# Output norm of the recurrent mixer: head variances summed to 16 rows, one root for them, spread back by products

## The chip, the cores and the metric

The kernel runs on one core of a Trainium2 chip. Its time is the device time of one execution in microseconds (us), lower being better; three executions of the kernel before had a median of 2326.71 us (2325.25 to 2373.94). Engines are called as in the profile: PE is TensorE's matmul side and PEld its weight loads, DVE is VectorE, ACT is ScalarE, POOL is GpSimd, SP is SyncE, which issues the weight DMAs.

## The reference, cut to what matters

The whole program is two transformer blocks on 512 tokens of 1024 features. The change touches the end of one mixer of the second block, which has 16 heads of 64 features:

```python
def rwkv7_mixer(z, mu, w0, w2, a0, a2, g2, k_k, k_a, r_k, lnx_w, lnx_b):
    ...
    g = jax.nn.sigmoid(zg) @ g2
    ...
    y = rwkv7_scan(hd(r), hd(decay), hd(k), hd(v), -kk, kk * a_h)
    mean = jnp.mean(y, axis=-1, keepdims=True)
    var = jnp.mean(jnp.square(y - mean), axis=-1, keepdims=True)
    y = ((y - mean) * lax.rsqrt(var + LNX_EPS)).reshape(B, S, R_WIDTH)
    y = y * lnx_w.astype(jnp.float32) + lnx_b.astype(jnp.float32)
    bonus = jnp.sum(hd(r) * hd(k) * r_k, axis=-1, keepdims=True) * hd(v)
    out = (y + bonus.reshape(B, S, R_WIDTH).astype(jnp.float32)) * g.astype(jnp.float32)
    return out.astype(z.dtype)
```

So each of the 16 heads has a mean and a variance per token, that is 16 x 512 values of each, and every element of y is scaled by the inverse root of its head's variance, then by a gain, shifted, added to the bonus and multiplied by the gate g.

## The kernel before, in words

Features lie on the 128 partitions and the 512 tokens along the free axis. The 1024 features of y are eight tiles of 128 x 512, each holding a pair of heads (p is the pair). Every engine runs the stages in one written order; stages are classes with one method for each engine (`tensor`, `scalar`, `vector`, `gpsimd`), and an engine does its part of one stage wholly before its part of the next. Semaphores alone tie the engines together.

The order around the change is: the scan (`RwkvScan`), `Begin` (splits the first weight unit of the gated projection into a high and a low part, L275 on ACT and L281 on DVE), `SplitTiles` for `gate_input` (L724: ACT copies eight tiles of the stage input to a high part; L728: POOL makes the low parts), then the changed stage `RwkvOutput`, `TableRows` (a few small operations, L1610 to L1621, and three POOL DMAs), `SplitTiles` for `rwkv_y` (L724 on ACT for the high parts of the norm's result; L728 on POOL for even and on DVE for odd tiles' low parts), and `Gated`, which runs sixteen projections of 24 products, in turn one of `gate_input` (its Tanh is L1833) and one of `rwkv_y`. The second projection of `Gated` is the first reader of the norm's result.

`RwkvOutput` before, by pair p:

- PE: a product with the block-diagonal matrix `head_mean` gives the head means on all 128 rows (L2427); after ACT's Square another such product gives the variances, again on 128 rows, so each head's value is repeated 64 times (L2432). Then eight gate products of two matmuls each, one with 128 and one with 32 contracted rows (L2438, L2439).
- DVE: subtracts the mean (L2462); adds the epsilon and stores the variance (L2466); then for each half of four pairs, on 128 x 2048 elements, three operations of a Newton step (L2474 to L2476), and for each pair in it three operations: gain and root (L2479), shift and bonus (L2480), gate (L2483).
- ACT: Square (L2448), then for each half Ln (L2452) and Exp (L2453) on 128 x 2048.

PSUM has eight banks. Three (`NA`) are the "acc" banks and five (`NX`) the "aux" banks; products that take a number t in one of these rings use bank t modulo 3 or 5. Before a product, `open_acc` or `open_aux` makes PE wait until the holder of the same bank, three (or five) numbers earlier, has been read out (`acc_drained`, `aux_drained`). The gate product of a pair is read out by L2483, the last of the pair's three DVE operations.

Weights stream through a ring of four 128 x 1024 units, filled by SP in order (L984). The two units of the gate products are released when the eighth gate product is done.

The stage `RwkvInputs` earlier in the same mixer already sums squares of pairs to 16 rows with a matrix `pick` (L1947), takes one root of 16 x 512 (L1995, L1996 on ACT, L2073 to L2075 on DVE) and spreads it with a matrix `spread`. Both matrices lie in the arena and are built there.

Of the kernel before, what the change touches and what calls it, by code (L numbers as in the profile page):

```python
# [23 lines left out]
ACT = mybir.ActivationFunctionType  # L24
ALU = mybir.AluOpType
AX = mybir.AxisListType

P = 128
S = 512
D = 1024  # L30
DT_ = D // P
NT = S // P
HD = 64
# [4 lines left out]
CH = 64  # L38
# [8 lines left out]
LNX_EPS = 64e-5  # L47
# [4 lines left out]
NA, NX = 3, 5  # L52
UNIT = 1024
BUCKETS = 32
EXP_TANH, LN_EXP = 0, 6
# [77 lines left out]
class Core:  # L133


    def __init__(self, nc, ctx):
        self.nc, self.ctx = nc, ctx
        self.units = []
        self.split = []
        self.n_used = 0  # L140
        self.n_acc = 0
        self.n_aux = 0
        self.count = {}
        self.stages = []
# [168 lines left out]
def row(ap):  # L313
    return ap.rearrange("p a b -> p (a b)")


class Stage:
# [7 lines left out]
    def tensor(self, pe):  # L325
        pass

    def vector(self, dve):
        pass

    def scalar(self, act):
        pass
# [2068 lines left out]
class RwkvOutput(Stage):  # L2401

    def __init__(self, k, scan, zg, zg_ready, y, bonus, var, guess, root):
        super().__init__(k)
        self.scan, self.zg, self.zg_ready, self.y, self.bonus = scan, zg, zg_ready, y, bonus
        self.var, self.guess, self.root = var, guess, root
        self.mt, self.vt = [], []
        for p in range(9):  # L2410
            if p < 8:
                self.mt.append(k.take_acc())
            if p:
                self.vt.append(k.take_acc())
        self.gt = [k.take_acc() for _ in range(8)]
        self.us = [k.take_unit(self.gt[-1]), k.take_unit(self.gt[-1])]
        self.sq0 = k.reserve("square", 8)
        self.guess_ready = k.sem("rwkv_guess_ready")
        self.var_ready = k.sem("rwkv_var_ready")

    def tensor(self, pe):
        k = self.k
        self.scan.wait_y(pe)
        for p in range(9):
            if p < 8:
                k.open_acc(pe, self.mt[p])
                pe.matmul(k.acc(self.mt[p]), k.const("head_mean"), self.y[:, p, :], start=True, stop=True).then_inc(  # L2427
                    k.acc_full, 1)
            if p:
                k.open_acc(pe, self.vt[p - 1])  # L2430
                pe.wait_ge(k.square_ready, self.sq0 + p)
                pe.matmul(k.acc(self.vt[p - 1]), k.const("head_mean"), k.square[:, (p - 1) % 4, :], start=True,  # L2432
                          stop=True).then_inc(k.acc_full, 1)
        pe.wait_ge(self.zg_ready, 2)
        w = [k.weights(pe, u) for u in self.us]
        for p in range(8):
            k.open_acc(pe, self.gt[p])
            pe.matmul(k.acc(self.gt[p]), w[0][:, p * P:(p + 1) * P], self.zg[:, 0, :], start=True, stop=False)  # L2438
            pe.matmul(k.acc(self.gt[p]), w[1][0:32, p * P:(p + 1) * P], self.zg[0:32, 1, :], start=False,  # L2439
                      stop=True).then_inc(k.acc_full, 1)  # L2440

    def scalar(self, act):
        k = self.k
        for p in range(8):
            k.wait_acc_drained(act, self.mt[p])
            if p >= 4:
                k.wait_acc_full(act, self.vt[p - 4])
            act.activation(k.square[:, p % 4, :], self.y[:, p, :], ACT.Square).then_inc(k.square_ready, 1)  # L2448
        for half in range(2):
            ps = slice(4 * half, 4 * half + 4)  # L2450
            act.wait_ge(self.var_ready, 4 * half + 4)
            k.after_act(act, act.activation(row(self.guess[:, ps]), row(self.var[:, ps]), ACT.Ln))  # L2452
            act.activation(row(self.guess[:, ps]), row(self.guess[:, ps]), ACT.Exp, scale=-0.5).then_inc(  # L2453
                self.guess_ready, 1)

    def vector(self, dve):
        k = self.k
        for p in range(9):
            if p < 8:
                y, t = self.y[:, p, :], self.mt[p]  # L2460
                k.wait_acc_full(dve, t)
                dve.tensor_tensor(y, y, k.acc(t), ALU.subtract).then_inc(k.acc_drained[t % NA], 1)  # L2462
            if p:
                t = self.vt[p - 1]
                k.wait_acc_full(dve, t)
                k.after_dve(dve, dve.tensor_scalar(self.var[:, p - 1, :], k.acc(t), LNX_EPS, None, ALU.add))  # L2466
                dve.nop().then_inc(self.var_ready, 1)
                dve.nop().then_inc(k.acc_drained[t % NA], 1)
        for half in range(2):
            ps = slice(4 * half, 4 * half + 4)  # L2470
            g, r, v = row(self.guess[:, ps]), row(self.root[:, ps]), row(self.var[:, ps])
            dve.wait_ge(self.guess_ready, half + 1)

            k.after_dve(dve, dve.tensor_tensor(r, g, g, ALU.mult))  # L2474
            k.after_dve(dve, dve.scalar_tensor_tensor(r, r, -0.5, v, ALU.mult, ALU.mult))
            k.after_dve(dve, dve.scalar_tensor_tensor(r, r, 1.5, g, ALU.add, ALU.mult))  # L2476
            for p in range(4 * half, 4 * half + 4):
                y = self.y[:, p, :]
                k.after_dve(dve, dve.scalar_tensor_tensor(y, y, k.vec("lnx_w", p), self.root[:, p, :], ALU.mult, ALU.mult))  # L2479
                k.after_dve(dve, dve.scalar_tensor_tensor(y, y, k.vec("lnx_b", p), self.bonus[:, p, :], ALU.add, ALU.add))  # L2480
                t = self.gt[p]
                k.wait_acc_full(dve, t)
                dve.tensor_tensor(y, y, k.acc(t), ALU.mult).then_inc(k.acc_drained[t % NA], 1)  # L2483

    def wait_out(self, eng, c):
        self.k.wait_acc_drained(eng, self.gt[c])
# [272 lines left out]
def build(nc, x, consts, vecs, weights, bucket, rel, rel_last, mem, lora_in, out):  # L2759
    with ExitStack() as ctx:  # L2760
        k = Core(nc, ctx)
# [31 lines left out]
        def view(at, shape, parts=P):  # L2793
            n = int(np.prod(shape))
            assert at + n <= ARENA, (at, shape)
            a = arena[0:parts, at:at + n]
            if len(shape) == 1:
                return a
            if len(shape) == 2:
                return a.rearrange("p (a b) -> p a b", b=shape[1])  # L2800
            return a.rearrange("p (a b c) -> p a b c", b=shape[1], c=shape[2])
# [17 lines left out]
        sums = view(20544, [2, 16 + S])  # L2819
# [18 lines left out]
        for p in range(H1 // 2):  # L2838
            ready = [lambda pe, p=p: k.wait_acc_drained(pe, pq.ts[p]),
                     lambda pe, p=p: k.wait_acc_drained(pe, pq.ts[4 + p]),  # L2840
                     lambda pe, p=p: k.wait_acc_drained(pe, pv.ts[p])]
            if p == 0:
                ready.append(lambda pe: pe.wait_ge(al.ready, H1))
            pairs.append(HeadPair(qk[:, p, :], qk[:, 4 + p, :],
                                  lambda j, e, p=p: v1[:, j, p * P + e * HD:p * P + (e + 1) * HD],
                                  lambda e, p=p: alibi[:, 2 * p + e, :], ready=ready))
# [35 lines left out]
        rr, kk, vv, aa, bb = (view(free + 4096 * i, [DT_, S]) for i in range(5))  # L2882
        zwa, zg, end = view(28672, [S]), view(29184, [2, S]), view(30208, [DT_, NCH])
        tail = 30272
# [3 lines left out]
        tmp = {}  # L2888
# [4 lines left out]
        for at, (name, n) in zip((38464, 38472, 38480, 38488, 38496), (("w0h", 8), ("a0h", 8), ("kah", 8), ("kac", 8), ("mu1", 27))):  # L2893
            tmp[name] = view(at, [n])
        inp = RwkvInputs(k, xs4, (rr, kk, vv), zwa, zg, aa, bb, end, lora, tmp, lambda e: n4.wait_dst(e, 7),
                         save_xn.wait_done, after=pd)
        inp.lora_loaded = load_lora.wait_done


        place = [view(S * i, [DT_, CH]) for i in range(8)] + [view(tail + S * i, [DT_, CH]) for i in range(15)]  # L2900
        place += [k.square[:, i, :].rearrange("p (a b) -> p a b", b=CH) for i in range(4)]
        names = ("x32", "x32", "x64", "x64", "rbt", "rbt", "d2", "d4", "d2t", "me0", "me1", "ml0", "ml1", "an", "q",
                 "akt", "mn", "g", "vn", "bn", "kn", "rkt", "rkk", "d", "dt")
# [3 lines left out]
        for n, shared in (("d8", "d"), ("d4t", "dt"), ("wt", "akt"), ("u", "mn"), ("sa", "g")):  # L2907
# [5 lines left out]
        scan = RwkvScan(k, inp, sbuf, ra)  # L2913
# [1 line left out]
        xs6 = SplitTiles(k, "gate_input", xn, view_r("gate_input_hi", 0, [DT_, S]),  # L2915
                         view_r("gate_input_lo", 24576, [DT_, S]),
                         lambda e, j: (scan.wait_end(e), load_xn.wait_done(e)), alone=True)
        outp = RwkvOutput(k, scan, zg, inp.zg_ready, rr, vv, aa, kk,
                          view(30272, [DT_, S]))
        merged = aa  # L2920
        tanh = view(34944, [2, S])
        tab, hot_in = view(36100, [3, HQ], parts=BUCKETS + 1), view(36200, [1024], parts=BUCKETS + 1)
# [13 lines left out]
        gate = view(32704, [NT, 48])  # L2936
# [31 lines left out]
        spread = Spread(k, kraw, kd, [nk[0].wait_dst, nk[1].wait_dst])  # L2968
# [4 lines left out]
        for pair in range(DT_):  # L2973
            g = pair // 2
# [24 lines left out]
        def add_half(i):  # L2999
            def vector(dve, t):  # L3000
                if i == 0:
# [22 lines left out]
                      n=N_MEM)  # L3024
# [170 lines left out]
```

## Time and profile before

| | us |
|---|---|
| median of three runs | 2326.71 |
| the profiled execution's own time | 2326.36 |
| its span | 2324.5 |
| PE busy in the span | 2181.3 (94%) |
| DVE busy | 1079.6 (46%) |
| ACT busy | 822.5 (35%) |
| POOL busy | 327.7 (14%) |
| chain that ended last | PE 86%, DVE 5%, ACT 4% |

The span is what the trace covers; the execution's own time is 1.86 us longer. Times of rows are counted from the span's start. The stage `RwkvOutput` lies between about 1043.8 and 1103.1 us, and the first product that reads its result starts at 1113.2. PEclk in a row of a stretch is the granted TensorE clock as a share of 2.4 GHz: 1.00 is that level and 0.50 the lower level of 1.2 GHz.

### The profile page before, as it was taken

How to read it: one execution, taken by the hardware profiler on the slowest of the kernel's cores; microseconds unless marked ns; L12 is line 12 of the kernel's file. 1: busy time of each engine (PE TensorE's matmuls, PEld its weight loads, DVE VectorE, ACT ScalarE, POOL GpSimd, SP SyncE). 2: the span in 40 equal slices, each digit the busy share in tenths (PEclk: the TensorE clock that was granted, in tenths of full speed). 3: DMA queues.
4: the chain of work that ended last, by engine and by line, in shares of the span. 5: the costliest groups of instructions: out<-in, count | busy, mean ns of one | idle time of the engine just before them, and what ended most of it. 6: DMA issues, size and time to landing. Idle time of an engine off the chain costs nothing.

```text
span 2324.5 us, 37479 instructions
## 1 busy us (share of the span) xinstructions
PE 2181.3 (94%) x16098; PEld 1672.8 (72%) x16098; DVE 1079.6 (46%) x1755; ACT 822.5 (35%) x1384; POOL 327.7 (14%) x404
## 2 busy tenths in 40 slices
PE   7989999998899899997998899988989889999999
PEld 6857888886566799992776565546769657888887
DVE  4265444444445544437325344554343445666522
ACT  3164323222355323333236135653233334222221
POOL 1441000001114200001100014652120001000000
PEclk9999999998999999997999889999989989999999
DMA  4112322222322100000244321002324102222222
GB/s 166 61 45 91 99 92 96 95 91 73 129 76 79 65 4 4 4 3 15 97 131 145 130 80 39 1 1 73 136 73 146 63 18 91 96 95 91 95 91 86
DMA packets 47844, 178.21 MB, mean 77 GB/s; under 512 B 5391, under 2 KB 5903, under 8 KB 46912
## 3 DMA queue, kind: packets, MB, share of 16 engines
q1 hardware_dynamic: 43488, 154.12, 19.9%
q0 software_dynamic: 4192, 21.70, 3.0%
q8 instruction: 128, 2.10, 0.4%
q14 instruction: 36, 0.29, 0.0%
HBM read 166.30 MB, written 10.55 MB: 76 GB/s over the span
## 4 chain that ended last, share of the span: by engine, by line
PE 86%; DVE 5%; ACT 4%; issue 2%; POOL 1%; DMA 1%; SPq 0%; DVEq 0%; ACTq 0%; POOLq 0%
PE ps L295 19%; PE ps L296 18%; PE ps L300 18%; PE ps L2171 9%; PE ps L682 4%; PE ps L1412 2%; PE ps L1160 2%; PE ps L2184 2%; PE ps L1144 1%; PE ps L671 1%; PE ps L1113 1%; ACT arena L1255 1%; DVE arena L1216 1%; PE ps L2539 1%; DVE arena L1200 1%
## 5 line engine op out<-in xcount | busy, mean ns | idle before, releaser
L281 DVE TENSOR_TENSOR w_lo<-wring,w_hi 128x1024 fp32r<-128x1024 f32 (+1 forms) x243 | 304.9, 1256 | 289.6 <-ACT w_hi L275 289.3
L275 ACT ACTIVATE w_hi<-wring 128x1024 fp32r<-128x1024 f32 (+1 forms) x243 | 254.0, 1046 | 520.6 <-PE ps L300 516.9
L2171 PE MATMUL ps<-arena 64*64 64x64 f32 x4096 | 135.2, 218 | 5.5 <-issue 4.4
L295 PE MATMUL ps<-ffn_input_hi,w_hi 128*128 128x512 f32 x352 | 139.5, 396 | 0.0
L296 PE MATMUL ps<-ffn_input_hi,w_lo 128*128 128x512 f32 x352 | 139.1, 395 | 0.0
L2171 PEld LDWEIGHTS ps<-arena 64*64 64x64 f32 x4096 | 129.8, 135 | 7.7 <-issue 5.8
L2271 ACT ACTIVATE arena<-ps 128x512 f32<-128x512 f32 x120 | 71.6, 597 | 178.0 <-PE ps L2171 178.0
L1302 POOL TENSOR_TENSOR arena<-arena 128x512 f32<-128x512 f32 (+3 forms) x160 | 111.3, 719 | 39.6 <-DVE arena L1208 34.6
L295 PE MATMUL ps<-mlp_input_hi,w_hi 128*128 128x512 f32 x256 | 101.6, 397 | 0.0
L295 PE MATMUL ps<-mlp_hi,w_hi 128*128 128x512 f32 x256 | 101.2, 395 | 0.0
L296 PE MATMUL ps<-mlp_hi,w_lo 128*128 128x512 f32 x256 | 101.2, 395 | 0.0
L296 PE MATMUL ps<-mlp_input_hi,w_lo 128*128 128x512 f32 x256 | 101.2, 395 | 0.0
L1255 ACT ACTIVATE arena<-arena 128x512 f32<-128x512 f32 (+3 forms) x160 | 88.2, 552 | 29.7 <-DVE arena L1200 29.6
L682 PEld LDWEIGHTS ps<-wring,arena 128*128 128x128 f32 x832 | 95.4, 195 | 1.1 <-issue 1.0
L682 PE MATMUL ps<-wring,arena 128*128 128x128 f32 (+1 forms) x832 | 95.4, 278 | 0.0
L295 PE MATMUL ps<-mixer_input_hi,w_hi 128*128 128x512 f32 (+1 forms) x216 | 89.8, 416 | 5.9 <-ACT mixer_input_hi L724 5.9
L300 PE MATMUL ps<-ffn_input_lo,w_hi 128*128 128x512 f32 x352 | 89.1, 395 | 0.0
L295 PE MATMUL ps<-gate_input_hi,w_hi 128*128 128x512 f32 x192 | 80.0, 416 | 8.7 <-DVE w_lo L281 7.2
L296 PE MATMUL ps<-mixer_input_hi,w_lo 128*128 128x512 f32 (+1 forms) x216 | 86.8, 402 | 0.0
L296 PE MATMUL ps<-gate_input_hi,w_lo 128*128 128x512 f32 x192 | 78.3, 408 | 0.0
L295 PEld LDWEIGHTS ps<-ffn_input_hi,w_hi 128*128 128x128 f32 x352 | 66.1, 188 | 16.3 <-issue 0.3
L300 PEld LDWEIGHTS ps<-ffn_input_lo,w_hi 128*128 128x128 f32 x352 | 66.1, 188 | 16.2
(389 smaller groups left out, 4426.3 us busy)
## 6 DMA issues: line engine op xcount, KB each, us to landing
wring<-weights SPq DMA_DIRECT2D x276, 512.0 KB, 3.3
bias_wide_scratch<-bias_line_scratch POOLq DMA_DIRECT2D x1, 4096.0 KB, 25.9
arena<-bias_wide_scratch POOLq DMA_DIRECT2D x1, 4096.0 KB, 17.1
wring<-weights SPq DMA_DIRECT2D x8, 384.0 KB, 2.9
arena<-x_t SPq DMA_DIRECT2D x4, 512.0 KB, 7.5
x_scratch<-arena POOLq DMA_DIRECT2D x1, 2048.0 KB, 7.8
xn_scratch<-arena POOLq DMA_DIRECT2D x1, 2048.0 KB, 6.5
arena<-xn_scratch POOLq DMA_DIRECT2D x1, 2048.0 KB, 8.6
```

The costliest lines, as they stand in the source:

```text
L275: act.activation(self.w_hi[:, m % SPLIT, 0:n], self.wring[:, g % RING, 0:n], ACT.Copy).then_inc(self.w_hi_ready, 1)
L281: dve.tensor_tensor(self.w_lo[:, m % SPLIT, 0:n], self.wring[:, g % RING, 0:n], self.w_hi[:, m % SPLIT, 0:n].bitcast(F32), ALU.subtract).t ...
L295: pe.matmul(out, hi[:, c, :], src.hi[:, at + c, :], start=(at + c == 0), stop=False)
L296: pe.matmul(out, lo[:, c, :], src.hi[:, at + c, :], start=False, stop=False)
L300: mm = pe.matmul(out, hi[:, c, :], src.lo[:, at + c, :], start=False, stop=(last and c == kc - 1))
L682: mm = pe.matmul(k.acc(t)[:, b * self.m:(b + 1) * self.m], self.src(c)[:, b * P:(b + 1) * P], w[:, c, :], start=(c == 0), stop=(c == total ...
L1160: mm = pe.matmul(out[e * HD:(e + 1) * HD, j * P:S], h.values(j, e), self.b.pt[e][:, COL[j]:COL[j] + S - j * P], start=(h.first and h.compr ...
L1255: ins = act.activation(seg, seg, ACT.Exp, bias=b.negmax[:, u % 2, c], scale=-1.0, accum_out=b.sum[:, u % 2, c])
L1302: pool.tensor_tensor(seg, seg, inv[:, e:e + 1].to_broadcast([P, P * (i + 1)]), ALU.mult).then_inc(self.scaled, 1)
L1412: mm = pe.matmul(k.acc(t)[:, 0:self.n], w[:, c, :], self.src(c), start=(c == 0), stop=(c == DT_ - 1))
L2171: mm = pe.matmul(cut(out, p, e), cut(lhs, p, e), right, start=(i == 0), stop=(i == len(terms) - 1))
L2271: act.activation(dst, k.aux(t).rearrange("p (a b) -> p a b", b=CH), ACT.Copy).then_inc(k.aux_drained[t % NX], 1)
```

## The change

Head variances are now summed to 16 rows, one for each head, in one aux bank: eight products of M = 16 columns with `pick` add up into it. Ln, Exp and the Newton step run once on 16 x 512. The root is spread back to 128 rows by eight products of 16 contracted rows with `spread`, each into an aux bank, which DVE reads in place of the stored root. Pair 0 to 2's gate products are issued before the first spread product, and each further one (pair p+3) right behind the spread product of pair p. A hand-written load of the table set with Ln and Exp stands before ACT's first Square. The arrays `var`, `guess` and `root` are no longer used; the scan's temporaries take 14 instead of 15 places in the arena's tail, so that `spread` survives the scan.

```diff
     def tensor(self, pe):
         k = self.k
         self.scan.wait_y(pe)
-        for p in range(9):
...
-                pe.matmul(k.acc(self.vt[p - 1]), k.const("head_mean"), k.square[:, (p - 1) % 4, :], start=True,
-                          stop=True).then_inc(k.acc_full, 1)
+        k.open_aux(pe, self.vt)
+
+        def sums(p):
+            pe.wait_ge(k.square_ready, self.sq0 + p + 1)
+            pe.matmul(k.aux(self.vt)[0:16, :], self.pick[:, p, :], k.square[:, p % 4, :], start=(p == 0),
+                      stop=(p == 7)).then_inc(self.square_summed if p < 7 else k.aux_full, 1)
+
+        for p in range(8):
+            k.open_acc(pe, self.mt[p])
+            pe.matmul(k.acc(self.mt[p]), k.const("head_mean"), self.y[:, p, :], start=True, stop=True).then_inc(
+                k.acc_full, 1)
+            if p >= 2:
+                sums(p - 2)
+        sums(6)
+        sums(7)
         pe.wait_ge(self.zg_ready, 2)
-        w = [k.weights(pe, u) for u in self.us]
+        for p in range(3):
+            self.gate(pe, p)
         for p in range(8):
...
+            if p == 0:
+                pe.wait_ge(self.normed, 1)
+            k.open_aux(pe, self.nt[p])
+            pe.matmul(k.aux(self.nt[p]), self.spread[:, p, :], k.root[0:16, :], start=True, stop=True).then_inc(k.aux_full, 1)
+            if p + 3 < 8:
+                self.gate(pe, p + 3)
 
     def scalar(self, act):
         k = self.k
+        k.act_tables(act, LN_EXP)
         for p in range(8):
             k.wait_acc_drained(act, self.mt[p])
             if p >= 4:
-                k.wait_acc_full(act, self.vt[p - 4])
+                act.wait_ge(self.square_summed, p - 3)
             act.activation(k.square[:, p % 4, :], self.y[:, p, :], ACT.Square).then_inc(k.square_ready, 1)
...
+        k.wait_aux_drained(act, self.vt)
+        y = k.root_y[0:16, :]
+        k.after_act(act, act.activation(y, k.root_in[0:16, :], ACT.Ln))
+        act.activation(y, y, ACT.Exp, scale=-0.5).then_inc(k.root_ready, 1)
 
     def vector(self, dve):
...
+        k.wait_aux_full(dve, self.vt)
+        dve.tensor_scalar(k.root_in[0:16, :], k.aux(self.vt)[0:16, :], 1.0 / HD, LNX_EPS, ALU.mult, ALU.add).then_inc(
+            k.aux_drained[self.vt % NX], 1)
+        dve.wait_ge(k.root_ready, self.root0 + 1)
+        g, r, m = k.root_y[0:16, :], k.root[0:16, :], k.root_in[0:16, :]
+        k.after_dve(dve, dve.tensor_tensor(r, g, g, ALU.mult))
+        k.after_dve(dve, dve.scalar_tensor_tensor(r, r, -0.5, m, ALU.mult, ALU.mult))
+        dve.scalar_tensor_tensor(r, r, 1.5, g, ALU.add, ALU.mult).then_inc(self.normed, 1)
+        for p in range(8):
+            y, n, t = self.y[:, p, :], self.nt[p], self.gt[p]
+            k.wait_aux_full(dve, n)
+            dve.scalar_tensor_tensor(y, y, k.vec("lnx_w", p), k.aux(n), ALU.mult, ALU.mult).then_inc(
+                k.aux_drained[n % NX], 1)
+            k.wait_aux_drained(dve, n)
+            k.after_dve(dve, dve.scalar_tensor_tensor(y, y, k.vec("lnx_b", p), self.bonus[:, p, :], ALU.add, ALU.add))
+            k.wait_acc_full(dve, t)
+            dve.tensor_tensor(y, y, k.acc(t), ALU.mult).then_inc(k.acc_drained[t % NA], 1)
```

`gate(pe, p)` is the pair of matmuls of L2438 and L2439 behind `open_acc`, as before.

## Rows read from the trace of the kernel before

**Rows 1.** The chain of waits, 1043 to 1114 us: start us, us, what.
```profile
1052.32 1.71 PE ps L2427 x2
...
1057.50 0.86 PE ps L2427 x2
...
1065.21 1.28 ACT L2452
...
1080.23 0.70 DVE arena L2483
1080.97 2.08 PE ps L2438 x2
...
1109.53 3.71 issue
1113.23 0.47 PE ps L295
```

**Rows 2.** Groups by line, 1044 to 1104 us: xcount, busy us, mean ns, idle before.
```profile
L2474 DVE TENSOR_TENSOR arena<-arena 128x2048 f32<-128x2048 f32 x2 | 4.6, 2288 | 4.5 <-ACT arena L2453 4.5
L2453 ACT ACTIVATE arena<-arena 128x2048 f32<-128x2048 f32 x2 | 3.8, 1910 | 0.0
L2466 DVE TENSOR_SCALAR arena<-ps 128x512 f32<-128x512 f32 x8 | 5.5, 691 | 7.6 <-PE ps L2432 7.2
```

**Rows 3.** Timeline of PE: start us, us, engine, line, operation, count, idle before and releaser.
```profile
1050.28 2.04 PE L2432 MATMUL ps<-square,consts_sb 128*128 128x512 f32 x2 [4.50 <-ACT square L2448]
...
1060.90 1.02 PE L2427 MATMUL ps<-arena,consts_sb 128*128 128x512 f32 x2
...
1068.28 1.13 PE L2438 MATMUL ps<-arena,wring 128*128 128x512 f32 x2
...
1070.38 1.12 PE L2438 MATMUL ps<-arena,wring 128*128 128x512 f32 x2
1071.44 1.12 PE L2439 MATMUL ps<-arena,wring 32*128 32x512 f32 x2
...
1084.97 2.08 PE L2438 MATMUL ps<-arena,wring 128*128 128x512 f32 x2
```

**Rows 4.** Timeline of DVE, same columns.
```profile
1062.04 0.69 DVE L2462 TENSOR_TENSOR arena<-arena,ps 128x512 f32<-128x512 f32 x1 [0.24 <-PE ps L2427]
...
1078.65 0.75 DVE L2479 SCALAR_TENSOR_TENSOR arena<-arena,vecs_sb 128x512 f32<-128x512 f32 x1
1080.83 0.74 DVE L2479 SCALAR_TENSOR_TENSOR arena<-arena,vecs_sb 128x512 f32<-128x512 f32 x1
...
1102.40 0.69 DVE L2483 TENSOR_TENSOR arena<-arena,ps 128x512 f32<-128x512 f32 x1
```

**Rows 5.** Stretches of PE: from:to, length, busy us (count), granted clock, DMA.
```profile
1050.00:1055.00 5.00, 4.72 (x6) 0.50 0.00 0
1056.00:1062.00 6.00, 6.00 (x15) 1.00 0.10 23
1066.00:1072.00 6.00, 6.00 (x14) 1.00 0.01 3
1081.00:1101.00 20.00, 20.00 (x20) 0.50 0.00 0
1865.00:1868.00 3.00, 0.95 (x5) 1.00 0.00 0
1868.00:1871.00 3.00, 2.73 (x9) 0.51 0.00 0
```

**Rows 6.** Timelines of PE, ACT and DVE in `RwkvInputs`, whose root has 16 rows.
```profile
659.77 1.03 PE L1947 MATMUL ps<-square,arena 128*16 128x512 f32 x2
660.74 0.50 PE L295 MATMUL ps<-mixer_input_hi,w_hi 128*128 128x512 f32 x1
...
666.07 0.63 ACT L1996 ACTIVATE root_y<-root_y 16x512 f32<-16x512 f32 x1
666.74 0.68 DVE L2073 TENSOR_TENSOR root<-root_y 16x512 f32<-16x512 f32 x1 [4.46 <-ACT root_y L1996]
```

More of the change, by code:

```diff
@@ L2401, with __init__, gate @@
 class RwkvOutput(Stage):
-    def __init__(self, k, scan, zg, zg_ready, y, bonus, var, guess, root):
+    def __init__(self, k, scan, zg, zg_ready, y, bonus, pick, spread):
         super().__init__(k)
-        self.scan, self.zg, self.zg_ready, self.y, self.bonus = scan, zg, zg_ready, y, bonus
-        self.var, self.guess, self.root = var, guess, root
-        self.mt, self.vt = [], []
-        for p in range(9):
[L2411 to L2414, printed above, removed]
+        self.scan, self.zg, self.zg_ready, self.y, self.bonus, self.pick, self.spread = (
+            scan, zg, zg_ready, y, bonus, pick, spread)
+        self.mt = [k.take_acc() for _ in range(8)]
         self.gt = [k.take_acc() for _ in range(8)]
         self.us = [k.take_unit(self.gt[-1]), k.take_unit(self.gt[-1])]
+        self.vt = k.take_aux()
+        self.nt = [k.take_aux() for _ in range(8)]
         self.sq0 = k.reserve("square", 8)
-        self.guess_ready = k.sem("rwkv_guess_ready")
-        self.var_ready = k.sem("rwkv_var_ready")
+        self.root0 = k.reserve("root", 1)
+        self.square_summed = k.sem("rwkv_square_summed")
+        self.normed = k.sem("rwkv_root_ready")
+    def gate(self, pe, p):
+        k = self.k
+        w = [k.weights(pe, u) for u in self.us]
+        k.open_acc(pe, self.gt[p])
+        pe.matmul(k.acc(self.gt[p]), w[0][:, p * P:(p + 1) * P], self.zg[:, 0, :], start=True, stop=False)
+        pe.matmul(k.acc(self.gt[p]), w[1][0:32, p * P:(p + 1) * P], self.zg[0:32, 1, :], start=False,
+                  stop=True).then_inc(k.acc_full, 1)
     def tensor(self, pe):
@@ L2423, in tensor @@
         self.scan.wait_y(pe)
[L2424 to L2431, printed above, removed]
-                pe.matmul(k.acc(self.vt[p - 1]), k.const("head_mean"), k.square[:, (p - 1) % 4, :], start=True,
-                          stop=True).then_inc(k.acc_full, 1)
+        k.open_aux(pe, self.vt)
[11 more added lines that the diff above has]
+        sums(7)
         pe.wait_ge(self.zg_ready, 2)
-        w = [k.weights(pe, u) for u in self.us]
+        for p in range(3):
+            self.gate(pe, p)
         for p in range(8):
[L2437 to L2440, printed above, removed]
+            if p == 0:
[4 more added lines that the diff above has]
+                self.gate(pe, p + 3)
     def scalar(self, act):
         k = self.k
+        k.act_tables(act, LN_EXP)
         for p in range(8):
@@ L2446, in scalar @@
             if p >= 4:
-                k.wait_acc_full(act, self.vt[p - 4])
+                act.wait_ge(self.square_summed, p - 3)
             act.activation(k.square[:, p % 4, :], self.y[:, p, :], ACT.Square).then_inc(k.square_ready, 1)
[L2449 to L2454, printed above, removed]
+        k.wait_aux_drained(act, self.vt)
@@ L2456, in vector @@
+        y = k.root_y[0:16, :]
+        k.after_act(act, act.activation(y, k.root_in[0:16, :], ACT.Ln))
+        act.activation(y, y, ACT.Exp, scale=-0.5).then_inc(k.root_ready, 1)
     def vector(self, dve):
         k = self.k
[L2458 to L2483, printed above, removed]
+        for p in range(8):
+            y, t = self.y[:, p, :], self.mt[p]
+            k.wait_acc_full(dve, t)
+            dve.tensor_tensor(y, y, k.acc(t), ALU.subtract).then_inc(k.acc_drained[t % NA], 1)
@@ new lines, in vector @@
+        for p in range(8):
+            y, n, t = self.y[:, p, :], self.nt[p], self.gt[p]
[4 more added lines that the diff above has]
+            k.after_dve(dve, dve.scalar_tensor_tensor(y, y, k.vec("lnx_b", p), self.bonus[:, p, :], ALU.add, ALU.add))
+            k.wait_acc_full(dve, t)
+            dve.tensor_tensor(y, y, k.acc(t), ALU.mult).then_inc(k.acc_drained[t % NA], 1)
@@ L2897, in build @@
         inp.lora_loaded = load_lora.wait_done
-        place = [view(S * i, [DT_, CH]) for i in range(8)] + [view(tail + S * i, [DT_, CH]) for i in range(15)]
+        place = [view(S * i, [DT_, CH]) for i in range(8)] + [view(tail + S * i, [DT_, CH]) for i in range(14)]
         place += [k.square[:, i, :].rearrange("p (a b) -> p a b", b=CH) for i in range(4)]
@@ L2917, in build @@
                          lambda e, j: (scan.wait_end(e), load_xn.wait_done(e)), alone=True)
-        outp = RwkvOutput(k, scan, zg, inp.zg_ready, rr, vv, aa, kk,
-                          view(30272, [DT_, S]))
+        outp = RwkvOutput(k, scan, zg, inp.zg_ready, rr, vv, tmp["pick"], tmp["spread"])
         merged = aa
```

## The prediction

> **What bounds the kernel now.** I read the page first: PE is busy 94% of the span and carries 86% of the chain that ended last. The change touches one stage of some 60 us, so I went there. The chain of waits shows that here PE is not the bound alone. It runs through the variance products, then ACT's table loads, Ln and Exp, then DVE's Newton step and first pair, then PE's five remaining gate products, of which the first waits for DVE [rows 1]. The timeline of PE shows the pace of each product at two levels of the clock [rows 3], the stretches show when each level was granted [rows 5], and the timeline of DVE shows that it ends at 1102.40 + 0.69 = 1103.09 [rows 4]. The first reader of the result starts at 1113.23, behind 3.71 us in which PE has nothing to do [rows 1]. So what sets the end of this stage is DVE's last operation: behind it come ACT's high parts, DVE's four low parts and one L281, 1113.23 - 1103.09 = 10.14 us in all. I follow DVE's last operation and carry those 10.14 us along.
>
> **What goes.** Six Newton operations and the four Ln and Exp on 128x2048, 2.29 and 1.91 us each, with the four table loads before them (1.28 each), and eight L2466 of 0.69 us [rows 1, 2]. That looks like over 20 us of DVE's and ACT's work. It is no gain by itself: what counts is what DVE then waits for.
>
> **Front part.** The hand-written load (1.28 us by the automatic one in [rows 1]) stands ahead of the first Square, on the path; the first variance product was at 1050.28 [rows 3], so the first sum starts at 1051.56. The Trainium skill (ScalarE: Activation LUTs, section What ACT_TABLE_LOAD costs) adds a drain of some 1.38 us to each load; by it this term and every later time would be 1.4 us more. Behind it PE runs 13 products (five means, eight sums) without a gap, since DVE's and ACT's share of a pair (0.1 + 0.69 + 0.63) fits under the four products between a mean and its sum (two at the end). A product took 1.71 us at the lower clock and 0.86 at the upper, 0.88 with its gap [rows 1]; a sum to 16 columns took 0.97 (659.77 to 660.74) [rows 6]. If the clock returns as before, between 1055 and 1056 [rows 5], two and a half products are slow, and the sums are complete at 1065.1, about 1.2 us earlier than now. Root: DVE reads (0.12 + 0.69), ACT's two operations of 0.63 and DVE's three of 0.7 follow, 4.3 us, so the root is ready at 1069.4. PE meanwhile does gate products 0 to 2 at 2.10 us each (1068.28 to 1070.38), until 1071.4; the first spread product ends at 1072.3 (0.9; no row shows 16 contracted rows; the bounds are 0.86 and 1.05, the pace of the 32-row product [rows 3]). Three pairs "ahead" are nothing new: before, PE also had finished three gate products (the last at 1071.44 + 1.12) when it stopped for a bank [rows 3].
>
> **The middle, where it is decided.** DVE's three operations of a pair take 1080.23 + 0.69 - 1078.65 = 2.27 us, and its pace with nothing to wait for is 2.18 (1078.65 to 1080.83) [rows 1, 4]. But PE's order is spread p, gate p+3, spread p+1. Gate p+3 takes the acc bank of gate p (three banks), and that bank is free only after DVE's last operation on pair p. Behind gate p+3, on the same queue, stands spread p+1, without which DVE cannot start pair p+1. So for p = 0 to 4 both engines take turns: 0.12 from a product's end to DVE (1061.92 to 1062.04), 2.27 on DVE, 0.05 back to PE (1080.92 to 1080.97), the gate product, the spread product. With the upper clock a turn is 0.12 + 2.27 + 0.05 + 2.10 + 0.90 = 5.4 us; with the lower one the gate product takes 4.00 (1080.97 to 1084.97) and the spread product 1.71 to 2.00: 8.15 to 8.44, I take 8.3 [rows 1, 3, 4]. Before, DVE waited for nothing between pairs, because the stored root was there and gate products ran beside it.
>
> **Which clock.** PE would be idle 2.4 us and busy 3.0 us of each turn. The nearest stretch is 1865 to 1871: after 0.95 us of products in 3 us, a gap that ended at 1868.27, the level was 1.00 and then 0.50 [rows 5]. And the same gate products, once at the lower level, did not leave it in 20 us without a gap (1081 to 1101), although they held the upper one from 1066 to 1072 [rows 5]. So I take it that the clock falls in the first turn and does not come back. The Trainium skill (TensorE: Matmul & The Clock Gate, section Why this matters for your kernels) warns only of idle gaps longer than the one of these turns, and has the clock back after a few us of steady matmuls; by it all turns would take 5.4 us, which is the second rival below, and both of the trace's stretches speak against it.
>
> **The sum.** Turn 1 half at each level, 6.9; turns 2 to 5 at 8.3, 33.2. The sixth spread product ends at 1072.3 + 6.9 + 33.2 = 1112.4. Then DVE has its last three pairs alone, 0.12 + 2.27 + 2 x 2.18 = 6.7, and ends at 1119.1, against 1103.1: +16.0 us.
>
> **Costed at nothing.** The Tanh of `Gated` needs a new table load, 1.28 us on ACT, since the Ln set is now in place; it lies behind L275 for the first reader's weights and its own product, whose next reader is a projection away. Without that cover it costs 1.28. The first projection of `Gated` follows PE's last spread product (about 1115.8) with some 8.5 to 10.3 us, ending by 1126.1, before 1119.1 + 10.1 = 1129.2. SP's queue holds the next weight loads until the last gate product, which moves about 10 us while their readers move 16. POOL's queue keeps its order. Moving the scan's temporaries changes no instruction.
>
> The profiled execution took 2326.36; 2342.4 after. The median of the runs lies 0.35 above it: **2342.7**.
>
> **Rivals.**
> 1. The clock does not return in the front part: no row shows full products in turn with 16-column ones at the lower level. Then 13 x 1.71 = 22.2 to 1073.8, gates 12.0 to 1085.8, spread 1.7 to 1087.5, five turns 41.5, 6.7: 1135.7, +32.6, 2359.3. With 2.0 for each sum it is 2362. For it: gate products stayed at the lower level for 20 us [rows 5]; against: each second one of those matmuls contracted 32 rows, and the sums contract 128.
> 2. The clock holds all through: 1072.3 + 27.0 + 6.7 = 1106.0, +2.9, 2329.6. For it: gate products with their 32-row halves held the upper level from 1066 to 1072 [rows 5], and a turn's gap is shorter than any behind which this stage lost it. Each turn before the fall takes 2.9 off the forecast.
> 3. Faster: the bank does not bind, that is, spread products keep ahead of DVE. DVE would run its eight pairs at 2.18 from 1072.4, ending at 1089.9, -13.2: 2313.5. It decides as soon as a turn takes less than (1103.1 - 6.7 - 1072.3) / 5 = 4.8 us. Against it stands the written order; even the upper clock's turn is 5.4.
>
> **How the numbers follow.** Forecast 0.55 (its own range, from falling in the third turn to falling at once plus the drain: 2336 to 2346), rival 1 0.2, rival 2 0.17, rival 3 0.05, something unseen 0.03. The range reaches from rival 2 to rival 1, 2329 to 2362, and leaves out rival 3 and the unseen. Two per cent, about what a measurement of this kernel can tell from no change, is 46.5 us, and the whole stage lasts some 60. None of the cases goes there; I leave 0.03 for slower, if the lower clock spreads into the following stages, and 0.01 for faster.
>
> **What would show it.** In the trace after: sums complete near 1065; the first spread product ends near 1072; for pairs 0 to 4 DVE idles before the gain operation until a spread product, and PE before the gate product until DVE's last operation, about 2.4 us each time; PEclk 0.50 from the first or second turn; DVE's last operation of the stage near 1119 and the first `rwkv_y` product near 1129. I am wrong if DVE runs its pairs back to back, if PEclk stays 1.00 in the turns, or if it is still 0.50 at 1060.

## The result

The changed kernel took 2343.97 us (median of four, 2342.78 to 2346.13) against 2326.75 before (median of four), a ratio of 1.0077 with a 95% interval of 1.006 to 1.0095: 17 us slower. The forecast was 2342.7, +16.0. One execution of the kernel before, 2373.94, was in a slower state and is left out of the ratio.

In the profiled execution the span grew from 2324.5 to 2341.0 us. DVE's busy time fell from 1079.6 to 1062.9 and ACT's from 822.5 to 813.5: the saved work is real, and the kernel is slower. Where the time went is read from the changed stage. First the timeline of PE of the changed kernel (start us, us, engine, line, operation, count, idle before and its releaser). L2442 are means, L2437 sums to 16 columns, L2426 and L2427 the gate product's two matmuls, L2455 the spread product:

```profile
1051.47 1.73 PE L2437 MATMUL ps<-square,arena 128*16 128x512 f32 x2 [4.98 <-ACT square L2466]
...
1058.12 1.13 PE L2442 MATMUL ps<-arena,consts_sb 128*128 128x512 f32 x2
...
1062.15 1.13 PE L2442 MATMUL ps<-arena,consts_sb 128*128 128x512 f32 x2
1063.21 2.75 PE L2437 MATMUL ps<-square,arena 128*16 128x512 f32 x6
...
1072.12 1.02 PE L2455 MATMUL ps<-root,arena 16*128 16x512 f32 x2
1075.58 2.05 PE L2426 MATMUL ps<-arena,wring 128*128 128x512 f32 x2 [2.44 <-DVE arena L2494]
1077.56 2.07 PE L2427 MATMUL ps<-arena,wring 32*128 32x512 f32 x2
1079.43 1.91 PE L2455 MATMUL ps<-root,arena 16*128 16x512 f32 x2
1083.78 2.04 PE L2426 MATMUL ps<-arena,wring 128*128 128x512 f32 x2 [2.44 <-DVE arena L2494]
```

The timeline of DVE in the same kernel; L2489, L2492 and L2494 are the three operations of a pair:

```profile
1073.18 0.75 DVE L2489 SCALAR_TENSOR_TENSOR arena<-arena,vecs_sb,ps 128x512 f32<-128x512 f32 x1 [3.05 <-PE ps L2455]
...
1081.37 0.75 DVE L2489 SCALAR_TENSOR_TENSOR arena<-arena,vecs_sb,ps 128x512 f32<-128x512 f32 x1 [5.94 <-PE ps L2455]
...
1114.15 0.75 DVE L2489 SCALAR_TENSOR_TENSOR arena<-arena,vecs_sb,ps 128x512 f32<-128x512 f32 x1 [5.94 <-PE ps L2455]
...
1120.05 0.69 DVE L2494 TENSOR_TENSOR arena<-arena,ps 128x512 f32<-128x512 f32 x1
```

The two releasers name each other: PE's gate matmul waits 2.44 us for DVE's last operation of a pair, DVE's first operation of the next pair waits 5.94 us for PE's spread product. That happens five times, in turns of 8.19 us (1073.18 to 1081.37, and (1114.15 - 1073.18) / 5). DVE ends at 1120.74, against 1103.09 [rows 4]. The stretches of PE (from:to, length, busy us, count, granted clock) show at which level the turns ran:

```profile
1056.00:1062.00 6.00, 6.00 (x13) 1.00 0.07 23
1066.00:1072.00 6.00, 6.00 (x12) 1.00 0.00 0
1077.00:1118.00 41.00, 31.24 (x34) 0.50 0.10 38
```

### The profile page after: what moved, and what is told of

It is laid out like the page before. It is cut to its first block, busy times and chain, and to the rows that moved or that the text cites. A ratio compares the mean times of both kernels' runs of the same rounds, so it can differ in the third digit from the quotient of the medians.

```text
span 2341.0 us, 37481 instructions
## 1 busy us (share of the span) xinstructions
PE 2191.7 (94%) x16114; PEld 1673.5 (71%) x16114; DVE 1062.9 (45%) x1745; ACT 813.5 (35%) x1380; POOL 327.4 (14%) x404
## 4 chain that ended last, share of the span: by engine, by line
PE 86%; DVE 5%; ACT 4%; issue 2%; POOL 2%; DMA 1%; SPq 0%; DVEq 0%; ACTq 0%; POOLq 0%
PE ps L295 19%; PE ps L296 18%; PE ps L300 18%; PE ps L2171 8%; PE ps L682 4%; PE ps L1412 2%; PE ps L1160 2%; PE ps L2184 2%; PE ps L1144 1%; PE ps L671 1%; PE ps L1113 1%; ACT arena L1255 1%; DVE arena L1216 1%; PE ps L2550 1%; DVE arena L1200 1%
## 5 line engine op out<-in xcount | busy, mean ns | idle before, releaser
L296 PEld LDWEIGHTS ps<-ffn_input_hi,w_lo 128*128 128x128 f32 x352 | 66.1, 188 | 16.1 <-issue 0.2
```

The lines of the kernel that those rows point to most:

```text
L296: pe.matmul(out, lo[:, c, :], src.hi[:, at + c, :], start=False, stop=False)
```

## The experiments

Times are medians, each with its ratio to the kernel before on the same chip (whose medians there were 2325.2 to 2326.5). To compare traces I use the stretch from the start of the first spread product to the end of DVE's last operation, since the stage starts at different times (its first mean product between 1042.40 and 1045.76): in the changed kernel 1072.12 to 1120.74, 48.6 us.

### Is it the order? One, two and four pairs ahead

```diff
-            pe.matmul(k.aux(self.nt[p]), self.spread[:, p, :], k.root[0:16, :], ...)
-            if p + 3 < 8:
-                self.gate(pe, p + 3)
+        for p in range(8 + n):                      # n = 1, 2 or 4
+            if p < 8:
+                pe.matmul(k.aux(self.nt[p]), self.spread[:, p, :], k.root[0:16, :], ...)
+            if 0 <= p - n < 5:
+                self.gate(pe, p - n + 3)
```

One ahead: 

> The changed kernel with the spread products one pair ahead only (0, 1, gate 3, 2, gate 4, ...). Theory A: PE's gate and spread product per turn now set the pace, 3.0 us at the upper clock (2318 us in all) or 5.7 to 5.8 us at the lower (2332 us). Theory B: 2343 to 2345.

Two ahead: 

> The changed kernel with three spread products before gate product 3, gate products as they were. If the order is all that matters, 2313 us. If the 32-row matmuls matter too, PEclk falls to 0.50 within the gate products and stays there, five turns of 5.7 us: 2326 to 2332.

Four ahead: 

> The changed kernel with five spread products (pairs 0 to 4) issued before gate product 3, and then gate and spread products in turn. Theory A (the order makes PE and DVE take turns, and the gap takes the clock down): DVE runs its eight pairs back to back at 2.18 us; if PEclk stays 1.00 DVE's last operation is at about 1091 us and the kernel takes 2314 us; if PEclk falls during the five small products, PE's five gate products at 4.0 us set the end, 1104 and 2327. Theory B (the loss is in the front part or in DVE reading the root from PSUM): 2343 to 2345 as changed.

Measured: 2332.87 (1.0029, 1.0019 to 1.0038), 2330.4 (1.0018, 1.0008 to 1.0027) and 2327.68 (1.0007, 0.9998 to 1.0017). So some 11, 14 and 16 of the 17 us come back by the order of PE's instructions alone, with every operation as it was. Theory B, that the front or the read of the root from PSUM costs the time, falls; DVE's first operation of a pair took 0.75 us with the root in PSUM as with the stored one [rows 4]. All three lie where the expectation had them for the lower clock (2332, 2326 to 2332, 2327), and none beats the kernel before. The timeline of PE with four ahead says why:

```profile
1070.83 5.14 PE L2455 MATMUL ps<-root,arena 16*128 16x512 f32 x10
1075.89 2.08 PE L2426 MATMUL ps<-arena,wring 128*128 128x512 f32 x2
1077.90 2.07 PE L2427 MATMUL ps<-arena,wring 32*128 32x512 f32 x2
1079.77 1.91 PE L2455 MATMUL ps<-root,arena 16*128 16x512 f32 x2
1081.61 2.08 PE L2426 MATMUL ps<-arena,wring 128*128 128x512 f32 x2
```

and its stretches:

```profile
1076.00:1101.00 25.00, 25.00 (x26) 0.50 0.00 0
```

PE has no gap, yet each turn takes 5.7 us (1075.89 to 1081.61), all of it PE at the lower level. The clock fell during five spread products in one piece (near 1074.5) and did not come back in 25 us of matmuls without a gap. Two ahead show the same over 30 us:

```profile
1078.00:1108.00 30.00, 30.00 (x36) 0.50 0.12 42
```

DVE now waits ahead of its last operation of a pair, for the gate product, so its pairs do not run back to back as theory A had it for the upper clock. Its row with four ahead:

```profile
1085.79 0.69 DVE L2495 TENSOR_TENSOR arena<-arena,ps 128x512 f32<-128x512 f32 x1 [3.58 <-PE ps L2427]
```

### Is it the clock? The gaps filled

```diff
             pe.matmul(k.aux(self.nt[p]), self.spread[:, p, :], k.root[0:16, :], ...)
             if p + 3 < 8:
+                k.open_aux(pe, self.nt[p + 1])
+                for i in range(2):
+                    pe.matmul(k.aux(self.nt[p + 1]), k.const("head_mean"), k.square[:, i, :], start=True, stop=True)
                 self.gate(pe, p + 3)
```

> The changed kernel and its order, with two products of 128 x 512 that nothing reads put into each of the five gaps ahead of gate products 3 to 7 (added work; the output is the same). Theory A, the clock part of it: PEclk stays 1.00, a turn takes 5.4 us instead of 8.2, and the kernel 2330 us. If the clock falls all the same, each turn gets about 1 us longer, 2349 us. Theory B (clock without part in it): 2344 or more.

Measured 2332.44 (1.0028, 1.0019 to 1.0038): ten products more, and some 11 us less than the changed kernel by the ratios. Its timeline of PE; L2459 are the added products:

```profile
1073.58 1.98 PE L2459 MATMUL ps<-square,consts_sb 128*128 128x512 f32 x4
1076.09 1.10 PE L2426 MATMUL ps<-arena,wring 128*128 128x512 f32 x2 [0.53 <-DVE arena L2497]
...
1081.54 1.10 PE L2426 MATMUL ps<-arena,wring 128*128 128x512 f32 x2 [0.53 <-DVE arena L2497]
```

Its stretches:

```profile
1074.00:1089.00 15.00, 13.42 (x29) 1.00 0.00 0
1090.00:1093.00 3.00, 3.00 (x5) 0.50 0.00 0
1093.00:1103.00 10.00, 9.47 (x21) 0.98 0.10 28
```

The order is untouched and the turns are still there, at 5.45 us (1076.09 to 1081.54) where the forecast's turn at the upper clock was 5.4; one turn was 6.4, with 3 us at the lower level. So with the turns left as they are, some 11 of the 17 us are the clock and the rest the turns themselves (forecast for turns at the upper clock: +2.9; measured with the lapse and all: +7.0 on that chip). The two parts do not add up: the new order gave back 11 to 16 us with the clock still at 0.50, because PE's work then lies beside DVE's. Either mend alone takes away most of the loss.

### What kept the clock down: gate matmuls over 128 rows

```diff
-        pe.matmul(k.acc(self.gt[p]), w[1][0:32, p * P:(p + 1) * P], self.zg[0:32, 1, :], ...)
+        pe.matmul(k.acc(self.gt[p]), w[1][:, p * P:(p + 1) * P], self.zg[:, 0, :], ...)
```

In both kernels of this section the gate leaves out its last 32 terms.

In the kernel before: 

> The kernel before with the same edit of the gate products (same part left out). There PE is busy without a gap from 1081 on. Theory A1: PEclk is 1.00 again about 5 us after 1081, not at 1107, and the gate products end near 1093 instead of 1101; DVE's end is not touched, so the kernel stays within 2 us of 2326.7. Theory A2: PEclk stays 0.50 to 1106 as before.

In the changed kernel: 

> The changed kernel with the second matmul of each gate product over 128 rows in place of 32 (it reads the first plane of the gate input, and 96 of its weight rows are zero, so the gate leaves out its last 32 terms). Same number of matmuls, same columns. Theory A1 (the 32-row matmuls keep the clock from coming back): PEclk comes back to 1.00 within the turns at least for a time, and the kernel takes 2330 to 2341 us. Theory A2 (the 2.4 us gap alone keeps it down): 2344 us, PEclk 0.50 through the turns.

Kernel before: 2325.46 (0.9999, 0.999 to 1.0009). Its timeline of PE:

```profile
1080.13 2.08 PE L2438 MATMUL ps<-arena,wring 128*128 128x512 f32 x2 [9.38 <-DVE arena L2483]
...
1083.70 1.75 PE L2438 MATMUL ps<-arena,wring 128*128 128x512 f32 x2
...
1086.15 1.02 PE L2438 MATMUL ps<-arena,wring 128*128 128x512 f32 x2
1087.01 1.02 PE L2439 MATMUL ps<-arena,wring 128*128 128x512 f32 x2
...
1095.79 2.08 PE L2438 MATMUL ps<-arena,wring 128*128 128x512 f32 x2 [6.04 <-DVE arena L2483]
```

The level is back about 5 us after PE resumed, where with 32-row matmuls it stayed at 0.50 for the 20 us of [rows 5]; and the kernel's time does not change, because there DVE sets the end (1102.26 against 1103.09). Theory A1 holds on the clock and on the time. It missed on the gate products, which were to end near 1093: the last one had to wait 6.04 us for its bank, until DVE was through with pair 4, and ended near 1099, at the lower level again. In the changed kernel the same edit gives 2338.51 (1.0058, 1.004 to 1.0076), within the 2330 to 2341 of A1. Its stretches:

```profile
1080.00:1095.00 15.00, 10.12 (x11) 0.50 0.00 0
1096.00:1098.00 2.00, 1.25 (x3) 1.00 0.00 0
1100.00:1102.00 2.00, 2.00 (x3) 0.50 0.00 0
```

The clock comes back and is lost again in the next gap. So both hold it down: the turns' gaps, and the 32-row matmuls. The gain is the clock alone, since at the lower level a turn took 8.20 us, for 8.19 in the changed kernel. The turn's two ends in its timeline of PE:

```profile
1084.41 2.04 PE L2426 MATMUL ps<-arena,wring 128*128 128x512 f32 x2 [2.44 <-DVE arena L2494]
...
1092.61 2.05 PE L2426 MATMUL ps<-arena,wring 128*128 128x512 f32 x2 [2.44 <-DVE arena L2494]
```

### Both causes mended: a version faster than both kernels

This joins the new order (two or four pairs ahead) with gate matmuls over 128 rows. The gate's sum is complete here: the 96 added rows are zero on both sides:

```diff
+        for lo, hi in ((32, 64), (64, 128)):
+            seq(dve, dve.memset(self.zg[lo:hi, 1, :], 0.0))      # in the input stage
...
+        pe.matmul(k.acc(self.gt[p]), w[1][:, p * P:(p + 1) * P], self.zg[:, 1, :], ...)
```

Two ahead: 

> The changed kernel with three spread products before gate product 3 (two pairs ahead) and the second matmul of each gate product over all 128 rows, 96 of them zeroed on both sides by two small memsets in the input stage (the output is the same). If the two causes add up (order, and a clock that these products let go), PEclk stays 1.00 to the end of the gate products, PE's five last gate and spread products take 3.0 us each from 1075.5, DVE ends near 1091, and the kernel takes 2313 us, 12 below the kernel before. Rival (the clock falls in the short gap or the spread products all the same): as with five spread products ahead, 2325 to 2329.

Four ahead: 

> Five spread products ahead and gate products over 128 rows, 96 of them zero (same output). PE has no gap here, but five spread products of 16 rows stand in one piece (4.6 us). If that piece takes the clock down, it is 0.50 from 1076 and back some 5 to 9 us later: 2318 to 2322 us. If not, 2313.

Two ahead: 2318.14 (0.9967, 0.9957 to 0.9976), between the forecast of 2313 and the rival's 2325. Four ahead: 2315.16 (0.9958, 0.9943 to 0.9973), between its two forecasts too; that is some 10 us below the kernel before and some 28 below the changed one by the ratios. The intervals of the two overlap. The timeline of PE with four ahead:

```profile
1072.88 4.55 PE L2457 MATMUL ps<-root,arena 16*128 16x512 f32 x10
1077.36 1.83 PE L2428 MATMUL ps<-arena,wring 128*128 128x512 f32 x2
1078.98 1.92 PE L2429 MATMUL ps<-arena,wring 128*128 128x512 f32 x2
1080.82 1.22 PE L2457 MATMUL ps<-root,arena 16*128 16x512 f32 x2
1081.98 1.12 PE L2428 MATMUL ps<-arena,wring 128*128 128x512 f32 x2
...
1083.89 1.12 PE L2457 MATMUL ps<-root,arena 16*128 16x512 f32 x2
```

The clock falls just behind the piece of spread products (between 1077.5 and 1078), but is back by 1081, sooner than the 5 to 9 us expected, and turns take 2.96 us (1081.98 to 1084.94, the next gate product). DVE ends at 1092.85; the stretch from the first spread product is 20.0 us, against 31.1 with four ahead and 32-row matmuls and 48.6 in the changed kernel. The upper clock all through, which I had expected of two ahead, did not come: there it fell just behind the remaining gap of 0.72 us and was 0.50 from 1075 to 1087 (back by 1089). Its stretches:

```profile
1075.00:1087.00 12.00, 12.00 (x14) 0.50 0.00 0
```

So gate matmuls over 128 rows did not bring the clock back at once while a spread product of 16 rows stood behind each pair of them. This profile is of the slowest of ten executions; the fastest took 2312.15, what the forecast had for the upper clock, with a mean granted clock of 0.973 against 0.969; at which place it differed is not shown. The idea of the change, less work on DVE and ACT, is worth some 10 us once PE can follow. That is not the gate matmuls' own gain, for over 128 rows they gave the kernel before nothing (ratio 0.9999).

### The table loads

The load behind the last Square:

```diff
-        k.act_tables(act, LN_EXP)          # ahead of the first Square
...
+        k.act_tables(act, LN_EXP)          # behind the last Square
         k.wait_aux_drained(act, self.vt)
```

In the changed kernel: 

> The changed kernel with the table load moved from ahead of the first Square to behind the last. By the trace of the changed kernel ACT is idle 2.04 us there, so the 1.28 us load is hidden and the sums start 1.3 us earlier: 2342.7 us against 2344.0. If a load also drained the engine for 1.38 us, the front would gain 2.7 us and the load not be hidden wholly (2.66 against 2.04): 2342.0. Rival (the clock's return moves with the start): no change, 2344.

With four ahead: 

> Five spread products ahead and the table load behind the last Square together: 1.3 us less than with five spread products ahead alone; with PEclk 1.00 this is 2313 us, 13 to 14 us below the kernel before.

One load alone in the kernel before, in place of four: 

> The kernel before with one hand-written table load ahead of its first Ln instead of the four automatic ones. Of these four two are on the chain, and one remains; DVE's first Newton operation starts 1.3 us earlier (1070.4), the second half's root is not waited for: 2325.4 us. With a drain of 1.38 us to each load: 2324.0.

Measured: 2343.37 (1.0076, 1.0059 to 1.0093), 2327.24 (1.0003, 0.9993 to 1.0012) and 2325.59 (0.9996, 0.9986 to 1.0005). None is told from its base; a difference of 1.3 us is inside each interval, so the times settle nothing here. The traces do. ACT of the changed kernel with the late load:

```profile
1064.44 0.63 ACT L2465 ACTIVATE square<-arena 128x512 f32<-128x512 f32 x1 [1.39 <-DVE arena L2477]
1065.09 1.28 ACT L224 ACT_TABLE_LOAD   x1
1067.11 0.63 ACT L2469 ACTIVATE root_y<-root_in 16x512 f32<-16x512 f32 x1 [0.74 <-DVE root_in L2479]
```

L224 is the hand-written load. It is hidden, with 0.74 us to spare. But the gain at the front is mostly given back: its timeline of PE has

```profile
1050.84 1.89 PE L2437 MATMUL ps<-square,arena 128*16 128x512 f32 x2 [3.55 <-ACT square L2465]
1052.66 2.08 PE L2442 MATMUL ps<-arena,consts_sb 128*128 128x512 f32 x2
1054.66 1.89 PE L2437 MATMUL ps<-square,arena 128*16 128x512 f32 x2
...
1063.61 2.75 PE L2437 MATMUL ps<-square,arena 128*16 128x512 f32 x6
```

From the first sum to the last it is 15.5 us, against 14.5 in the changed kernel (1051.47 to 1065.96): one product more ran at the lower clock, whose return did not come earlier with the start (the trace with four ahead and the late load shows 15.5 too). In the kernel before with one load, DVE's first Newton operation starts 3.91 us after its last variance read starts (1067.18 to 1071.09), against 5.19 (1066.48 to 1071.67): 1.28 us, one load without any drain, as expected.

## Why the prediction was right, point by point

**Front part.** The sums started at 1051.47, forecast 1051.56. They were complete at 1065.96, forecast 1065.1. The term that was too small is the product: means and sums in turn took 1.01 us each at the upper clock ((1062.15 - 1058.12) / 4 in the trace after, 1058.12 being the mean two pairs earlier), not the 0.88 that means and variances with the same weights had taken. The prediction had read 0.97 for a sum itself [rows 6] and yet took 0.88 for all. That miss was partly made up by a clock that was back at about 1055. Root (1070.13 against 1069.4) and first spread product (ends 1073.14 against 1072.3) carry that 0.8 on. The term for the root was 0.1 too long (4.3, where its parts add up to 4.17, as measured), which cost nothing, because PE was the later of the two, as argued.

**The turns.** Exactly the five that were named, with both releasers as named; PE's gap 2.44 us, forecast 2.4; a turn 8.19, forecast 8.3 (gate product 4.05, spread product 1.71).

**The clock.** It fell at the end of the first gap and stayed at 0.50 through all five turns. I had given the first turn half at each level, 6.9 us; it took 8.19. That is the largest miss, 1.3 us, and with 0.1 less on each other turn (0.4 in all) and 0.8 more ahead of them DVE ended at 1120.74 for 1119.1. The Trainium skill (TensorE: Matmul & The Clock Gate, Why this matters for your kernels) would have had the clock hold over such gaps and come back in steady matmuls; the fall at the gap of 2.44 us, and at one of 0.72 us with two pairs ahead, and the 25 and 30 us without a gap at 0.50, go against both halves as a guide for this stage. Where all the gate matmuls contracted 128 rows and PE had no gap, the kernel before had it back after 5 us, which agrees with the second half. The second rival, built on that, would have been 2329.6.

**Costed at nothing.** ACT's new table load stands at 1127.26, behind the weights' high part, and delays nobody: DVE's low part for the first reader follows its own queue, and the first reader starts 10.12 us after DVE's end (1130.86), forecast 10.14. The Trainium skill (ScalarE: Activation LUTs, What ACT_TABLE_LOAD costs) adds a drain to each load; no trace here shows one: the load of [rows 1] starts at 1065.21 and its Ln at 1066.51, and one load less on the chain was 1.28 us.

**Rivals.** The first (clock not back in the front part) fell: PEclk was 1.00 from 1056. The third (spread products ahead of DVE) is what the reordering makes, and its price was right in kind. It left out that DVE back to back needs the upper clock too: the order alone gave no gain over the kernel before. With the gate matmuls over 128 rows as well the stretch takes 20.0 us and the stage ends 10.2 us before that of the kernel before, for 13.2 estimated.

**From the stage to the whole.** The first reader came 17.63 us later and the span grew by 16.5. So 1.1 us went missing later on. The largest shift that I found is in the compression of keys, where the changed kernel goes from 17.3 to 16.55 us behind the other. Its timeline of PE has

```profile
1339.68 0.40 PE L1742 MATMUL ps<-consts_sb,arena 124*128 124x124 f32 x2 [2.47 <-DVE arena L1692]
1340.35 0.40 PE L1742 MATMUL ps<-consts_sb,arena 124*128 124x124 f32 x2 [0.26 <-DVE arena L1692]
1340.60 0.68 PE L1751 MATMUL ps<-arena,wring 128*128 128x124 f32 x4
```

and that of the kernel before

```profile
1322.38 1.31 PE L1742 MATMUL ps<-consts_sb,arena 124*128 124x124 f32 x4 [2.47 <-DVE arena L1692]
1323.54 1.19 PE L1751 MATMUL ps<-arena,wring 128*128 128x124 f32 x4
```

These products run at the lower pace before and at the upper one now. I take that for chance of position and no effect of the change, and did not test it. The other eleven profiled runs bear on it: there the change of the span differs from that of the first reader's start by anything from 5.6 us less to 2.9 us more. So it is in part luck that the profiled execution came within 0.4 us of its forecast (2342.78 for 2342.4): the stage was 1.6 us longer than forecast, and the rest of the kernel gave 1.1 back.

**How fine a difference counts.** The prediction held two per cent, 46.5 us, for about what a measurement can tell from no change. The interval of the result is 0.2% to either side, so the 17 us stand clear of the noise; a difference of 1.3 us does not.

## What to carry to other kernels

Before you move a value from SBUF to a product that is made when it is needed, write down PE's queue with the bank that each product waits for: a product that waits for a reader, with that reader's own input queued behind it, makes two engines take turns, however little work is left. Put small products ahead, as far as there are banks: one, two and four pairs ahead gave back some 11, 14 and 16 us here. Then look at the granted clock of the stretch: gaps of 2.44 us took it down, filling them gave back some 11 us, and matmuls that use few rows kept it down for 25 us even without a gap.

## What was not expected of the hardware

- What made a product dear was the change between 128 rows and few, not the number of its rows. With matmuls of 128 and 32 rows in turn, each took 1.05 us at the upper level [rows 3]; with 128 rows in all of them 0.86 (1086.15 to 1087.01 in the kernel before so edited). But 16 rows in one piece took 0.86 too (1073.18 to 1074.04 with two ahead). So adding zero rows makes a product cheaper only where its neighbours have 128 rows. The three spread products of two ahead in its timeline of PE:

```profile
1073.18 2.73 PE L2455 MATMUL ps<-root,arena 16*128 16x512 f32 x6
```

- Gate products with a 32-row half kept the upper level where they had it (1066 to 1072 in both kernels). Once it was lost, they did not regain it in 20 us without a gap, nor in 25 and 30 us with spread products of 16 rows among them. With 128 rows throughout it was back about 5 us after PE resumed. With 128-row gate matmuls and 16-row spread products in turn it took some 3.5 us at the lower level in one trace (four ahead) and some 13.5 in another (two ahead).
- The clock fell at a gap of only 0.72 us that stood behind three spread products of 16 rows. It also fell within five of them with no gap at all: some 3.5 us into the piece with four ahead, and some 1 us into it with the late load as well; with 128-row gate matmuls it fell just behind the piece.
